# Weight loads of a decoder block issued in two halves each, with runs of 512 elements

### What is the reference?

```python
mod = jax.nn.silu(c) @ w_ada[l] + b_ada[l]
sh1, sc1, g1, sh2, sc2, g2 = jnp.split(mod, N_MOD, axis=-1)

h = layer_norm(x) * (1.0 + sc1[:, None]) + sh1[:, None]
proj = h @ w_in[l]                      # 1024 -> 3584
a_val, a_gate, u_pool, gate_a, gate_b = jnp.split(
    proj, [COL_A_VAL, COL_A_GATE, COL_POOL, COL_GATE_A], axis=-1)

ya = a_val * jax.nn.sigmoid(a_gate)
ya = causal_dwconv(ya, w_dw_a[l], b_dw_a[l])            # 31 taps
ya = jax.nn.silu(layer_norm(ya, ln_a_g[l], ln_a_b[l]))
ya = ya @ w_pw_a[l]
...
merged = jax.nn.sigmoid(gate_a) * ya + jax.nn.sigmoid(gate_b) * yb
mix = merged @ w_out[l]
x = layer_norm(ALPHA * x + g1[:, None] * mix, ln1_g[l], ln1_b[l])
...
f = (jax.nn.gelu(gt) * v) @ w_down[l]   # gated MLP, width 2816
x = layer_norm(ALPHA * x + g2[:, None] * f, ln2_g[l], ln2_b[l])
```

### What does the change do?

`w_in` (14 pieces), `w_pw` and the last third of `w_ada` are each loaded by two DMAs. Each of them takes one half of every stretch of 1024 elements, so that its contiguous runs have 512 elements (2 KB read, 1 KB written) where they had 2048, 4096 and 8192. The semaphores count both halves. The bytes, the destinations and the order of the loads stay; the two other thirds of `w_ada` and `w_pool` are loaded as before.

```diff
-    q_ada = [sig("q_ada%d" % p, 16) for p in range(3)]
+    q_ada = [sig("q_ada%d" % p, 32 if p == 2 else 16) for p in range(3)]
...
-    q_win = [sig("q_win%d" % m, 16) for m in range(14)]
-    q_wpw, q_wpool = sig("q_wpw", 16), sig("q_wpool", 16)
+    q_win = [sig("q_win%d" % m, 32) for m in range(14)]
+    q_wpw, q_wpool = sig("q_wpw", 32), sig("q_wpool", 16)
...
+        def load_halves(out, src, q):
+
+            for h in range(2):
+                e.dma_start(out=out.rearrange("p n k c -> p n (k c)")[:, :, 512 * h:512 * h + 512],
+                            in_=src.rearrange("p (n x) -> p n x", x=D)[:, :, 512 * h:512 * h + 512]).then_inc(q.sem, 16)
+
         def load_in(m):
-            e.dma_start(out=win[:, 2 * m:2 * m + 2, :, :].rearrange("p n k c -> p (n k c)"),
-                        in_=win_d[:, 2 * m * D:(2 * m + 2) * D]).then_inc(q_win[m].sem, 16)
+            load_halves(win[:, 2 * m:2 * m + 2, :, :], win_d[:, 2 * m * D:(2 * m + 2) * D], q_win[m])
...
-        e.dma_start(out=wpw[:, :, :].rearrange("p c d -> p (c d)"), in_=wpw_d).then_inc(q_wpw.sem, 16)
+        load_halves(wpw[:, :, :].rearrange("p c (k d) -> p c k d", d=P), wpw_d, q_wpw)
...
-        load_ada(2, ada_a)
+        load_halves(ada_a[:, :, :, :], wada_d[:, 2, :], q_ada[2])
```

More of the change, by code:

```diff
@@ L513, in mod_rows @@
         def mod_rows(p, stage, pair):
-            e.wait_ge(q_ada[p].sem, 16)
+            e.wait_ge(q_ada[p].sem, 32)
             e.wait_ge(*v_rep.at(0, 0))
@@ L582, in gate @@
                 if it == 0:
-                    e.wait_ge(q_win[6 + j].sem, 16)
+                    e.wait_ge(q_win[6 + j].sem, 32)
                 proj(it, 12 + 2 * j + w, pair[w]).then_inc(t_g.sem, 1)
@@ L630, in tensor_program @@
                 if it == 0:
-                    e.wait_ge(q_win[c].sem, 16)
+                    e.wait_ge(q_win[c].sem, 32)
                 proj(it, 2 * c, pair[0], first=(c == 0)).then_inc(t_a1.sem, 1)
@@ L637, in tensor_program @@
                 if it == 0:
-                    e.wait_ge(q_win[4 + g // 2].sem, 16)
+                    e.wait_ge(q_win[4 + g // 2].sem, 32)
                 proj(it, 8 + g, pool_bank[g]).then_inc(t_p.sem, 1)
@@ L658, in tensor_program @@
             if it == 0:
-                e.wait_ge(q_wpw.sem, 16)
+                e.wait_ge(q_wpw.sem, 32)
                 e.wait_ge(q_wpool.sem, 16)
```

### What did one profiled run look like?

The page is one execution under the profiler, slowest core; times in us unless marked ns, Lnnn a source line. Parts: engine busy times, 40 slices in busy tenths (PEclk is TensorE's granted clock), DMA queues, the critical chain, the costliest instruction groups (busy, mean ns, idle before and its releaser), DMA issues.

```text
span 1741.6 us, 24348 instructions; the slowest of 8 cores (1721.0 to 1741.6 us)
## 1 busy us (share of the span) xinstructions
PE 1591.3 (91%) x8387; PEld 732.3 (42%) x8528; DVE 1233.0 (71%) x1761; ACT 856.5 (49%) x1581; POOL 514.3 (30%) x735
## 2 busy tenths in 40 slices
PE   0718689999999999999979999999999999999997
PEld 0403234444444444444434444444444444444443
DVE  2204268686867777588968969779698697796986
ACT  1405253727282736363553736637447275474560
POOL 2201123232333242432321513405324144052340
PEclk9958889999999999999999999999999999999999
DMA  8992436574758585797772221222212222221101
GB/s 163 182 170 82 88 122 141 123 171 113 183 122 175 121 170 125 173 215 160 181 193 85 85 61 67 82 73 71 73 73 86 73 73 73 85 85 50 72 1 61
DMA packets 102346, 196.06 MB, mean 113 GB/s; under 512 B 39552, under 2 KB 60288, under 8 KB 100608
## 3 DMA queue, kind: packets, MB, share of 16 engines
q1 hardware_dynamic: 90112, 151.76, 31.2%
q0 software_dynamic: 7504, 38.54, 13.9%
q10 hardware_dynamic: 4608, 4.20, 0.8%
HBM read 180.53 MB, written 56.13 MB: 136 GB/s over the span
## 4 chain that ended last, share of the span: by engine, by line
PE 80%; DMA 10%; DVE 4%; ACT 2%; issue 1%; SPq 1%; POOL 0%; DVEq 0%; ACTq 0%; POOLq 0%
PE ps L691 32%; PE ps L705 17%; PE ps L553 17%; PE ps L615 6%; DMA sb_taps<-glu 4%; PE ps L592 3%; DMA glu<-sb_glu 2%; PE ps L564 2%; DMA sb_ada_b<-wada 2%; SPq L316 1%; PE ps L601 1%; PE ps L541 1%; DMA sb_xr<-x 1%; DVE sb_sc L1141 1%; DVE sb_yg L1141 1%
## 5 line engine op out<-in xcount | busy, mean ns | idle before, releaser
L691 PE MATMUL ps<-sb_hT,sb_wup 128*128 128x512 bf16 x2760 | 608.6, 380 | 8.0 <-DVE sb_sc L1141 5.0
L691 PEld LDWEIGHTS ps<-sb_hT,sb_wup 128*128 128x128 bf16 x2816 | 275.6, 98 | 339.6 <-DVE sb_sc L1141 7.3
L553 PE MATMUL ps<-sb_hT,sb_win 128*128 128x512 bf16 x1757 | 397.8, 381 | 19.5 <-DVE sb_g1b L1079 14.8
L705 PE MATMUL ps<-sb_wdn,sb_gT 128*128 128x512 bf16 x1380 | 305.2, 380 | 8.0 <-DVE sb_sc L1141 6.5
L553 PEld LDWEIGHTS ps<-sb_hT,sb_win 128*128 128x128 bf16 x1792 | 175.9, 98 | 233.4 <-DVE sb_g1b L1079 15.3
L1293 POOL TENSOR_TENSOR sb_gT<-sb_yg,sb_sc 128x512 bf16<-128x512 f32 x176 | 226.3, 1288 | 73.0 <-ACT sb_yg L901 58.8
L705 PEld LDWEIGHTS ps<-sb_wdn,sb_gT 128*128 128x128 bf16 x1408 | 138.0, 98 | 174.0 <-DVE sb_sc L1141 7.0
L1282 POOL TENSOR_TENSOR sb_mg<-sb_sc 128x512 bf16<-128x512 f32 x64 | 105.6, 1651 | 233.1 <-DVE sb_sc L1013 233.1
L915 ACT ACTIVATE sb_yg<-ps,sb_cols 128x512 f32<-128x512 f32 x176 | 137.4, 781 | 69.3 <-PE ps L691 69.0
L915 ACT ACTIVATE sb_sc<-ps,sb_cols 128x512 f32<-128x512 f32 x176 | 135.9, 772 | 44.6 <-PE ps L691 37.5
L1138 DVE SCALAR_TENSOR_TENSOR sb_sc<-ps,sb_cols,sb_sc 128x511 f32<-128x511 f32 x176 | 131.0, 744 | 27.6 <-ACT sb_stash L918 26.1
(11 more groups left out here) (106 smaller groups left out, 1514.1 us busy)
## 6 DMA issues: line engine op xcount, KB each, us to landing
sb_xr<-x SPq DMA_DIRECT2D x64, 512.0 KB, 6.7
sb_xs<-x SPq DMA_DIRECT2D x60, 512.0 KB, 4.6
sb_taps<-glu SPq DMA_DIRECT2D x128, 135.0 KB, 6.2
x<-sb_xr SPq DMA_DIRECT2D x32, 512.0 KB, 4.4
out<-sb_xs SPq DMA_DIRECT2D x32, 512.0 KB, 2.6
wsc<-wff POOLq DMA_DIRECT2D x21, 512.0 KB, 6.6
sb_win<-win POOLq DMA_DIRECT2D x14, 512.0 KB, 58.4
sb_wup<-wsc SPq DMA_DIRECT2D x14, 512.0 KB, 11.6
```

The source lines that it names most:

```text
L553: mm = e.matmul(ps[:, b, :], lhsT=win[:, k, kc, :], rhs=hT[it % 2][:, kc, :], start=(kc == 0), stop=(kc == KC - 1))
L691: mm = e.matmul(ps[:, b, :], lhsT=wup[n][:, w, kc, :], rhs=hT[0][:, kc, :], start=(kc == 0), stop=(kc == KC - 1))
L705: mm = e.matmul(ps[:, b, :], lhsT=gT[:, n, s * P:(s + 1) * P], rhs=wdn[:, n, h * 512:(h + 1) * 512], start=(n == 0), stop=(n == NFF - 1))
```

### How fast was the old version?

| | before |
|---|---|
| median of 3 runs | 1738.0 us (1736.86 to 1738.78) |
| the profiled execution's own time | 1743.1 us |
| its span, slowest core | 1741.6 us |
| TensorE matmuls busy | 1591.3 us, 91% of the span |
| VectorE, ScalarE, GpSimd busy | 1233.0, 856.5, 514.3 us |
| TensorE busy in 53 to 85 us, of 32.00 | 28.85 us, granted clock 1.00 |
| TensorE busy in 85 to 132 us, of 47.00 | 7.13 us, granted clock 0.57 |
| TensorE busy in 132 to 179 us, of 47.00 | 41.29 us, granted clock 0.92 |
| DMA share in those three stretches | 1.03, 1.00, 0.21 |

### What did the forecast say?

The prediction took late taps to bound the first tile's convolution, and TensorE to be the limit behind it. 46 us saved, less 8 and 8 given back, leaves 30 us: 1708 us, range 1697 to 1734.

### What happened to the run time?

New time over old: 0.9876, so faster.

The changed kernel takes 1718.5 us, median of 4 runs (1713.09 to 1856.79), against 1738.4 us before; the ratio is 0.9876, 95% interval 0.9849 to 0.9903, which is 21.6 us less (17 to 26). One of the 4 runs, the one of 1856.79 us, had the four cores of one die at a granted clock of 0.90 and is left out of the ratio. The profiled execution took 1713.1 us, its span is 1711.5 us.

What follows compares the result with a forecast made beforehand.

Steps and rivals of the forecast that it cites:

- Which wait goes, and why: First tile's convolution: TensorE waits 40.4 us for taps, because engines alternate one weight packet and one taps packet.
- The counts that the prediction cited: DMA queues over 46 us: weights 1169 packets at 0.47 us each, taps 2019 packets at 0.089 us each.
- What falls away: First tile's convolution: group 0 ready when the gates end, others nearly keeping up; at most 53 - 7 = 46 us saved.
- What is given back: Later weights: 6 to 10 us at projections before the convolution; gates 2 to 7 may wait some us.
- The price of a weight packet: Weight queue: a packet of a quarter of the size should take 0.10 to 0.13 us.
- the extra cost of 10 to 20%: Weight loads: 10 to 20% more per packet, used in estimating 6 to 10 us lost at the projections.
- The sum: Whole kernel: 46 us saved, 8 and 8 given back, leaves 30 us; the rest shifts as a whole.
- The way to the other side: Weight stream: fixed cost makes short packets 0.2 us, first-tile projections wait, about 1750 us; slower had chance 0.14.

### Why was the prediction right, and where its sum was not?

**Which wait goes, and why: right.** It was said that in the first tile TensorE stands because the convolution's taps (shifted rows of its input, read in four groups) share the DMA engines with the weight loads, packet for packet, so that the length of a weight packet sets the taps' pace. This is the main cause of the 21.6 us (ratio 0.9876). In the stretch from 85 to 112 us the two queues moved 972 and 971 packets before and 2044 and 2051 after, and TensorE's wait for taps in the first tile fell from 40.4 to 15.2 us. Loads in two DMAs with the long runs kept gave a ratio of 1.0002; runs of 1024 elements gave 0.9936, runs of 512 0.9876. Cutting the taps' own packets in half, with the weights untouched, doubled the wait for the first group, from 12.7 to 27.3 us.

The counts that the prediction cited, 1169 and 2019 packets from 85 to 131 us, did not show the turns: that stretch includes the time behind 123 us, when the weights were nearly through and the taps moved nearly alone. Of the 0.40 to 0.47 us for a weight packet 0.365 us were measured from 85 to 112 us. For the last groups of taps the account had no term: before, from 114 to 123 us, they moved beside packets of 16 KB, 1.3 us a round, and 855 of the 2048 packets of the tile's taps moved only from 123 us on.

**Which loads carry it: not said, and shown.** Those that move beside the taps: `w_pw` and pieces 8 to 13 of `w_in`, which were not tested apart. With pieces 0 to 7 of `w_in` left in long runs the ratio was 0.9877; with `w_ada` left whole 0.9835; with `w_ada` alone in short runs 0.9995.

**What falls away: the step that failed.** The prediction took the convolution's stretch from 53 us down to 7, since the first group would be there when the gates (the products with `w_in` just ahead of it) end "and the others keep up nearly": 46 us. Measured from the end of the gates it went from 53.2 to 113.5 - 85.6 = 27.9 us, so 25.3 us fell away; in the mean of the eight cores it was 54.3 to 24.4, 29.9 us. The first group was there after a wait of 1.9 us. The others did not keep up: a group of taps had been priced at 6 to 7 us, and came 6.7 to 8.2 us behind the last, while its matmuls take 1.91 us at full clock. Three such intervals are 22.4 us, and the prediction's own price would have said 18 to 21. Between them TensorE stood idle, and the matmuls behind each wait ran at the lower of the clock's two levels, 1.2 GHz (granted clock 0.50 from 94 to 98 us): 3.60 us for 32, against 1.91 us for the first group at 2.4 GHz (1.00 from 87 to 90 us).

**What is given back: overestimated.** 6 to 10 us were set down for the projections before the convolution and some 8 us for the gates behind it. The gates before the convolution ended 85.6 - 84.5 = 1.1 us later on the slowest cores and 3.3 us later in the mean of the eight (83.4 to 86.7 us). The second was nothing: TensorE waited for no piece of `w_in` behind the convolution, on any core. The price of a weight packet, 0.10 to 0.13 us, was right (0.121 us), so was the extra cost of 10 to 20%, as cost per MB (12 to 17%), and the last piece came some 11 us later, as said (10). But the gates, one every 4.5 us, need it only near 149 us in the changed kernel, when it had been there since 35.8 + 101.1 = 137 us at the latest on this core. It was lateness with slack, and the prediction had charged for it.

**The sum.** 46 - 8 - 8 = 30 was forecast; measured at gate 2 of the first tile it is 25.3 (144.7 to 119.4 us) on the slowest cores, and 29.9 - 3.3 = 26.6 us at the convolution's end in the mean of the eight. The two errors, 16 us too much taken off and 13 us too much given back, stood against each other; that the sum came so near is luck. In that mean the convolution ended at 111.1 us instead of 137.7, the second tile's first product with `w_out` began 27.0 us sooner (233.5 to 206.5) and the MLP 29.7 us (785.5 to 755.8): behind the first tile the work shifts nearly as a whole, as forecast. The profiled execution took 30.0 us less, 1743.1 to 1713.1 us, but the one before lay 4.7 us above its median and the one after was the shortest of its kernel; two others took 1716.9 and 1720.2 us. In all three the mean of the eight cores' spans is nearly the same (1703.2, 1704.8 and 1704.5 us, against 1734.6 us in the profiled execution before), while the slowest core, which the metric takes, is at 1711.5, 1715.4 and 1718.6 us. So the measured gain is 21.6 us, with an interval of 17 to 26, and the difference to 30.0 is in the scatter of the slowest core from one execution to the next.

**The way to the other side: did not come.** It needed a short casting packet of 0.2 us; it took 0.121 us. Per MB that is still 12 to 17% more engine time than with the long packets. The Trainium skill, page "Perfetto Trace Analysis", section "DMA Optimizations", calls larger DMAs the way to more bandwidth. The measured price agrees in its sense; the kernel got faster all the same, because the bytes that waited were not those that TensorE waited for.

### What carries over to other kernels?

Where a bulk load and a small urgent transfer share the DMA engines, look at the packets of the two queues in a stretch where both have work: if the counts are equal, as here, the urgent one is paced by the length of the other's packets, and shorter runs in the bulk load speed it up at some cost in bandwidth. Only those bulk loads matter that move beside the urgent transfer. Before charging for what then comes later, look up when it is needed; and when a wait becomes a chain of shorter ones, count them all, and the lower clock behind each.

### What had not been expected of the hardware

The turns are exact over tens of microseconds and independent of size: 972 to 971 with weight packets of mostly 4 KB written beside taps of 1080 bytes, 1040 to 1039 with taps of 540 bytes, 1796 to 1797 with 2 KB, 2044 to 2051 with 1 KB, and 113 to 120 while weight packets of 16 KB move.

A count in one window does not give the distance of the groups, though. A group is 512 packets, which at 971 in 27 us is 14.2 us before; groups 0 and 1 stood 19.0 us apart, where the prediction had 16 to 18. In the list of packets, q1 moved 561 between them, 500 of the taps and 61 of 4 bytes, beside 563 of the weights, of which 457 had 4 KB and, near the end, 41 had 16 KB. So the 4-byte packets take turns too, and the pace falls as the neighbour's packets grow. After, 512 at 2051 in 27 us is 6.7 us, and the groups stood 6.7 to 8.2 us apart. Ahead of the last one q1 moved 215 packets of taps and already 181 of 4 KB of the load behind them; why that group ended so late isn't shown, as the trace does not say which engine moved what.
